# A two-layer backbone step on one core: norm sums and residual shifts on GpSimd, weight splits and modulation buffers of one stage rearranged

### What is the reference?

```python
# u = x*(1+scale)+shift with (shift, scale, gate) from the conditioning
# x <- LayerNorm(ALPHA*x + gate*f(u)), four times; f in this order:
#   mLSTM | attention with one output projection; dense SwiGLU (D_FF = 2816);
#   bidirectional SSD mixer; top-2-of-8 SwiGLU experts
def layer_norm(x, g, b):
    xf = x.astype(jnp.float32)
    mu = xf.mean(-1, keepdims=True)
    var = jnp.mean(jnp.square(xf - mu), -1, keepdims=True)
    return ((xf - mu) * lax.rsqrt(var + EPS) * g.astype(jnp.float32) + b.astype(jnp.float32)).astype(x.dtype)

def ada_mods(cvec, w, b):                 # once a layer: the modulations
    m = jax.nn.silu(cvec) @ w + b
    return [t[:, None, :] for t in jnp.split(m, 6, axis=-1)]
```

### What does the change do?

For each norm it names the blocks whose shift moves (`SHIFTED`) and how many blocks are summed elsewhere (`SUMMED`). Blocks in `SHIFTED[ln]` get their residual shifted by POOL before z is formed, so that DVE's subtraction behind z goes away. In norms 0 and 2 POOL adds up the first six shifted blocks and their squares, and PE takes one matmul of each sum instead of six. In all norms POOL centers blocks 4 to 7 with a copy of the mean that ACT makes (`meanr`), where DVE did it. The `dt` and first `xbc` tiles are split by ACT and DVE behind down block 6, with the high parts in another place (`spare`). The last 16 modulation tiles go through four buffers (three of them in `uT`), two or three behind each of blocks 0 to 5.

```diff
+ADA_UP, ADA_TURN = 32, (0, 2, 3, 1)
+        SHIFTED = (range(2, KB), (), range(3, KB), range(2, KB))
+        SUMMED = (6, 0, 6, 0)
+        MID = KB // 2
...
+            def shifted(ln):
+                gp.wait_ge(S("dev_ready"), DEV * ln + 1)
+                for b in SHIFTED[ln]:
+                    nc.gpsimd.tensor_tensor(xT[:, b, :], xT[:, b, :], stdr[:, :], ALU.subtract) \
+                        .then_inc(S("ax_ready"), 1)
+            def summed(ln):
+                for b in range(1, SUMMED[ln]):
+                    gp.wait_ge(S("dev_ready"), DEV * ln + b + 2)
+                    step(nc.gpsimd.tensor_tensor(dsum, zT[:, 0, :] if b == 1 else dsum, zT[:, b, :], ALU.add))
+                    gp.wait_ge(S("sq_ready"), (KB + 2) * ln + b + 1)
+                    k = nc.gpsimd.tensor_tensor(sqT[:, 0, :], sqT[:, 0, :], sqT[:, b, :], ALU.add)
+                    if b + 1 < SUMMED[ln]:
+                        step(k)
+                k.then_inc(S("ax_ready"), 1)
+            def centered(ln):
+                gp.wait_ge(S("sq_ready"), (KB + 2) * (ln + 1))
+                for b in range(MID, KB):
+                    nc.gpsimd.tensor_tensor(zT[:, b, :], zT[:, b, :], meanr, ALU.subtract).then_inc(S("ax_ready"), 1)
...
-            ada_tiles(1, 2 * ADA)
-            for n, name, hi, width in ((SPLIT_DT, "dt", dthi, 1024), (SPLIT_X, "xbc", xhi[0], 2048)):
-                s = FIRST[name] % RING
-                gp.wait_ge(S("ffw_hi"), n + 1)
-                nc.gpsimd.tensor_tensor(slot_r(s)[:, 0:width], slot(s)[:, 0:width], hi.bitcast(F32), ALU.subtract) \
-                    .then_inc(S("ffw_lo"), 1)
+            ada_tiles(1, ADA_UP)
+            for n in range(ADA_UP, 2 * ADA):
+                b = ADA_TURN[n % 4]
+                if n == ADA_UP + 1:
+                    gp.wait_ge(S("up_mm"), FFB)
+                if b < 2 or n >= ADA_UP + 4:
+                    gp.wait_ge(S("ada_used"), ADA_REST + n - (1 if n == ADA_UP else 3))
+                ada_tile(1, n, b, ada_down[b])
+            centered(1)
             residual(1)
...
+                nc.scalar.activation(meanr, ps[:, 6, 0:T], ACT.Copy).then_inc(S("sq_ready"), 1)
...
-                elif b == KB - 1:
+                elif b == KB - 2:
+                    act.wait_ge(S("mods_ready"), 3)
                     act.wait_ge(*tile_ready(FIRST["dt"]))
                     nc.scalar.activation(dthi, slot(FIRST["dt"] % RING)[:, 0:1024], ACT.Copy) \
                         .then_inc(S("ffw_hi"), 1)
+                    x_split(0)
                 else:
                     root_table()
                 square(1, b)
             deviation(1)
-            x_split(0)
...
-                if b >= first:
+                if b >= first and b not in SHIFTED[ln]:
                     for k in range(0 if b == first else b, b + 1):
                         V.tensor_tensor(zT[:, k, :], zT[:, k, :], stdr[:, :], ALU.subtract) \
                             .then_inc(S("dev_ready"), 1)
...
-                    if b + 2 < KB:
+                    if b + 2 < MID:
                         center(b + 2)
...
-                if b < 5:
-                    for _ in range((3, 3, 3, 3, 4)[b]):
-                        ada1_block(0, 6, done)
+                if b < 6:
+                    for _ in range((3, 3, 2, 3, 3, 2)[b]):
+                        ada1_down(done)
                         done += 1
...
+            def sums(ln):
+                pe.wait_ge(S("ax_ready"), ax_count(ln, "summed", 1))
+                M.matmul(ps[:, 6, 0:T], onesm[:, :], dsum, start=True, stop=False)
+                M.matmul(ps[:, 7, 0:T], onesm[:, :], sqT[:, 0, :], start=True, stop=False)
...
                 if b == first:
                     first_mean(ln)
-                elif b == first + 1:
-                    moments(ln, *range(b))
-                elif b > first:
-                    moments(ln, b - 1)
-                if b == KB - 1:
-                    moments(ln, b)
+                elif SUMMED[ln] and b == KB - 2:
+                    sums(ln)
+                elif SUMMED[ln] and b == KB - 1:
+                    moments(ln, KB - 2, KB - 1)
```

More of the change, by code:

```diff
@@ L281, in build @@
         hx = Rounded("arena", RING * SLOT + xdt_end - RING * SLOT)
-        xhi, dthi = [hx.take(2048) for _ in range(2)], hx.take(1024)
+        spare_hi, dthi = rounded("spare", 0, 2048), rounded("spare", 2048, 1024)
+        ohi3, ohi4 = hx.take(2048), hx.take(2048)
+        xhi = [spare_hi, ohi4]
         cb = wb.take(T)
@@ L421, in ready, with ax_count @@
                 self.eng.wait_ge(sem, count)
-        DEV = 2 * KB + 1
+        SHIFTED = (range(2, KB), (), range(3, KB), range(2, KB))
+        SUMMED = (6, 0, 6, 0)
+        MID = KB // 2
+        DEV = 1 + KB + 1 + MID
+        def ax_count(ln, part, n=0):
+            parts = ("shifted", "summed", "centered", "residual")
+            at = 1
+            for k in range(ln + 1):
+                for name, size in zip(parts, (len(SHIFTED[k]), SUMMED[k] > 0, KB - MID, KB)):
+                    if (k, name) == (ln, part):
+                        return at + n
+                    at += size
         SPLIT_DT = FFB + KB
@@ L613, in _ @@
                 gp.dma_start(o["new_ssd"][g], snew).then_inc(S("ssd_stored"), 16)
+            shifted(2)
+            summed(2)
+            centered(2)
             residual(2)
@@ L1187, in modulate, with residual_in @@
                         after(b)
-            def residual_in(ln, b, first, z):
-                step.done(z, S("z_ready"), KB * ln + b + 1)
+            def residual_in(ln, b, parts):
+                first = 2 if ln == 2 else 1
+                if b in SHIFTED[ln]:
+                    v.wait_ge(S("ax_ready"), ax_count(ln, "shifted", b - first))
+                for grp in range(2):
+                    out, y, x, gate = parts(b, grp)
+                    z = V.scalar_tensor_tensor(out, y, gate, x, ALU.mult, ALU.add)
+                    if grp == 0:
+                        step(z)
+                if b == 0:
+                    step.done(z, S("z_ready"), ln + 1)
+                elif b in SHIFTED[ln]:
+                    z.then_inc(S("dev_ready"), 1)
+                else:
+                    step(z)
                 if b == first:
                     v.wait_ge(S("mean_mm"), 2 * ln + 1)
-                    step(V.tensor_scalar(stdr[:, :], ps[:, 6, 0:T], float(KB), None, ALU.mult))
-                if b >= first:
+                    step.done(V.tensor_scalar(stdr[:, :], ps[:, 6, 0:T], float(KB), None, ALU.mult),
+                              S("dev_ready"), DEV * ln + 1)
+                if b >= first and b not in SHIFTED[ln]:
                     for k in range(0 if b == first else b, b + 1):
@@ L1965, in after_block @@
                     first_mean(ln)
-                elif b == first + 1:
-                    moments(ln, *range(b))
-                elif b > first:
-                    moments(ln, b - 1)
-                if b == KB - 1:
-                    moments(ln, b)
+                elif SUMMED[ln] and b == KB - 2:
+                    sums(ln)
+                elif SUMMED[ln] and b == KB - 1:
+                    moments(ln, KB - 2, KB - 1)
+                elif not SUMMED[ln] and b > first:
+                    moments(ln, *(range(b) if b == first + 1 else (b - 1,)))
+                    if b == KB - 1:
+                        moments(ln, b)
             pe.wait_ge(S("cact_ready"), 1)
```

111 lines of the change are left out of this document (64 added, 47 removed).

### What does the profiler show before the change?

The page is one execution under the profiler, slowest core; times in us unless marked ns, Lnnn a source line. Parts: engine busy times, 40 slices in busy tenths (PEclk is TensorE's granted clock), DMA queues, the critical chain, the costliest instruction groups (busy, mean ns, idle before and its releaser), DMA issues.

```text
span 1761.2 us, 24446 instructions
## 1 busy us (share of the span) xinstructions
PE 1580.8 (90%) x9036; PEld 1437.7 (82%) x9036; DVE 1279.7 (73%) x1663; ACT 810.1 (46%) x1069; POOL 217.4 (12%) x234
## 2 busy tenths in 40 slices
PE   6989997899999985998998889489999999999983
PEld 6758784499999975996676689489999999999982
DVE  4868767478887868774776653758888888888864
ACT  0122221253332216543545631457777777777752
POOL 1201011020000112003331200101001011110100
PEclk9989997999999998998998989689999999999996
DMA  8534322345566531332211112649999999999932
GB/s 343 169 118 160 128 98 91 121 161 219 203 227 216 201 116 53 120 120 84 72 48 49 61 65 97 266 184 354 351 355 365 373 354 383 359 352 354 356 142 82
DMA packets 50480, 350.90 MB, mean 199 GB/s; under 512 B 6032, under 2 KB 6432, under 8 KB 22768
## 3 DMA queue, kind: packets, MB, share of 16 engines
q1 hardware_dynamic: 31392, 278.88, 41.4%
q0 software_dynamic: 18592, 69.61, 11.9%
q10 hardware_dynamic: 432, 1.57, 0.3%
HBM read 336.01 MB, written 14.03 MB: 199 GB/s over the span
## 4 chain that ended last, share of the span: by engine, by line
PE 69%; DVE 18%; issue 5%; DMA 4%; ACT 4%; DVEq 0%; SPq 0%; POOLq 0%; POOL 0%; ACTq 0%
PE ps L2496 27%; PE ps L2206 22%; PE ps L1992 3%; DVE arena_r L1757 2%; PE ps L2183 2%; DMA zT<-in_w_adav 2%; PE ps L2340 2%; PE ps L1940 2%; DMA spare<-in_w_adav 1%; DVE ps L1114 1%; DVE zT L1227 1%; DVE arena_r L1484 1%; DVE arena L1114 1%; PE ps L1954 1%; PE ps L1958 1%
## 5 line engine op out<-in xcount | busy, mean ns | idle before, releaser
L1757 DVE TENSOR_TENSOR arena_r<-arena,arena_r 128x2816 fp32r<-128x2816 f32 x132 | 406.0, 3089 | 58.7 <-ACT arena_r L1009 57.4
L2496 PE MATMUL ps<-arena_r,uT_r 128*128 128x352 f32 (+1 forms) x1188 | 366.5, 308 | 0.0
L1009 ACT ACTIVATE arena_r<-arena 128x2816 fp32r<-128x2816 f32 x132 | 337.3, 2556 | 43.9 <-PE ps L2496 43.9
L2496 PE MATMUL ps<-arena_r,zT_r 128*128 128x352 f32 x1408 | 346.7, 327 | 0.6 <-DVE uT_r L1849 0.6
L2206 PE MATMUL ps<-sqT_r,arena_r 128*128 128x384 f32 x1054 | 282.7, 344 | 21.7 <-DVE uT_r L1549 13.2
L2496 PEld LDWEIGHTS ps<-arena_r,zT_r 128*128 128x128 f32 x1408 | 247.6, 189 | 1.0 <-DVE uT_r L1849 1.0
L2496 PEld LDWEIGHTS ps<-arena_r,uT_r 128*128 128x128 f32 x1188 | 224.1, 189 | 0.0
L2206 PEld LDWEIGHTS ps<-sqT_r,arena_r 128*128 128x128 f32 x1054 | 195.1, 191 | 26.2 <-issue 21.1
L2206 PE MATMUL ps<-uT_r,arena_r 128*128 128x384 f32 x552 | 188.6, 342 | 0.0
L2496 PE MATMUL ps<-arena_r,spare_r 128*128 128x256 f32 x968 | 176.1, 284 | 3.0 <-DVE arena_r L1757 3.0
L2206 PE MATMUL ps<-arena_r,arena_r 128*128 128x384 f32 x848 | 162.5, 346 | 10.8 <-DVE arena_r L1664 5.1
(11 more groups left out here) (425 smaller groups left out, 2386.7 us busy)
## 6 DMA issues: line engine op xcount, KB each, us to landing
arena<-in_w_moe SPq DMA_DIRECT2D x132, 1408.0 KB, 8.1
arena<-in_w_up SPq DMA_DIRECT2D x22, 1024.0 KB, 4.9
zT<-in_w_adav POOLq DMA_DIRECT2D x40, 512.0 KB, 4.6
spare<-in_w_adav POOLq DMA_DIRECT2D x24, 512.0 KB, 4.9
arena<-in_w_xbc SPq DMA_DIRECT2D x12, 1024.0 KB, 4.8
arena<-in_w_down SPq DMA_DIRECT2D x8, 1408.0 KB, 6.3
sqT<-in_w_adav POOLq DMA_DIRECT2D x16, 512.0 KB, 3.8
arena<-in_w_z SPq DMA_DIRECT2D x8, 1024.0 KB, 4.8
```

What stands on the lines that cost most here:

```text
L1009: nc.scalar.activation(whi[s % PAIRS], slot(s % MRING), ACT.Copy) \
L1757: V.tensor_tensor(wlo[s % PAIRS], slot(s % MRING), whi[s % PAIRS].bitcast(F32), ALU.subtract) \
L2496: m = M.matmul(out, a, b, start=first and n == 0, stop=last and n == 2)
```

### How long did it take before?

| what | value |
|---|---|
| median of three runs | 1760.69 us (1758.88 to 1761.11) |
| profiled execution, its own time | 1762.86 us |
| its span in the profile | 1761.2 us |
| PE busy | 1580.8 us, 90% |
| DVE busy | 1279.7 us, 73% |
| ACT busy | 810.1 us, 46% |
| POOL busy | 217.4 us, 12% |
| mean granted TensorE clock | 0.944 of full speed |

### Did it help?

The kernel now needs 1.7% less time.

| kernel | median of runs | ratio to before, 95% interval |
|---|---|---|
| before | 1760.90 us (1758.88 to 1764.68) | |
| changed | 1730.57 us (1728.33 to 1732.53) | 0.9825 [0.9803, 0.9847] |
| changed, measured again in a later group | 1735.39 us (1724.59 to 1739.80) | 0.9844 [0.9813, 0.9875] |

A forecast was written before the change was run, and what follows sets the result against it. PE was taken as the bound, 69% of the chain, partly waiting for DVE; 12.9 + 1.0 + 10.7 + 3.5 + 3.3 = 31.4 us off 1760.7 gave 1729.3 us, range 1724 to 1742.

The forecast's parts named there:

- Sums on POOL: Norms 0 and 2: ten moment matmuls fewer on PE in each, 6.45 us each, 12.9 us in all.
- signs of being right: Listed trace signs; the one meant here: POOL's 128x384 instructions near 0.8 us.
- The line through 128x512 and 128x2048: POOL's time for 128x384, from rows of 1.044 and 4.49 us: 0.76 us, taken as 0.8.
- room: Norm 0: 19.6 us for POOL's 16 instructions before PE needs the sums, 1.2 us each.
- all issued by then: Norm 0: the six DMA issues ahead of POOL's shifts in its queue were claimed to be over already.
- Shift: DVE's subtraction behind the last z leaves the path: 0.5 us each in norms 0 and 2, 0 in norm 3.
- Down stage: Four buffers end DVE's waits for modulation loads that hold up PE: 10.7 us, ends 4 and 10.7.
- Weight splits: Norm 1: without POOL's split the first multiplication goes from 4.01 back to 0.55 us, 3.5 us.
- Centering: Norm tails: four subtractions off DVE, 0.7 us each in norms 0 to 2, 1.2 in norm 3, 3.3 together.
- The rivals: Engines in each other's way 0.13, down stage stays late 0.11, sums don't pay 0.07, slower 0.04.
- POOL and DVE do get in each other's way: Norm 0 and the tails: POOL instructions take 1.37 us beside busy DVE, gain only 18.4 us, 1742 us; chance 0.13.
- the fear: Norms: POOL, starved by dense DVE work, sets the pace; 1789 us at 2.5 us an instruction; chance 0.04.

The follow-up runs named there:

- sums_norm1: Changed kernel with norm 1's residual shift (blocks 2 to 7) and sums of its first six blocks also on POOL; 1734.86 us, ratio 0.9844.
- old_turns: Changed kernel, still with four buffers, with the old number of modulation tiles behind the down blocks (3, 3, 3, 3, 4); 1732.52 us.
- tiles_last: Changed kernel with the up stage's last two modulation tiles behind the last hidden block instead of one ahead of it; 1727.12 us, ratio 0.9818.

### Why was the prediction right, point by point?

*Sums on POOL.* Forecast 12.9 us, shown 12.7 by putting them back. The step that was off is POOL's time: 0.98 to 1.03 us an instruction, not 0.8, so this one of the signs of being right did not come. The line through 128x512 and 128x2048 was the wrong row to lean on; the 128x512 row taken whole (1.04) was nearly exact. With 1.0 us, some 0.07 us between instructions and 2 us behind a weight split, norm 0 uses 19.21 us of a room of 19.15, which the sum put at 19.6. The forecast room of several us was not there, and that the term came out right is luck: the bound was just kept. Nor were the six DMA issues "all issued by then"; they held the first shift back by some 0.4 us. Norm 2 had 3.3 us left (POOL done at 1061.61, `sums` at 1064.91).

*Shift.* Forecast 1.0, shown 1.13 + 0.54 = 1.7 us. Missed was that POOL's sums start earlier when z needs no shift behind it. Norm 3: nothing, as forecast. Its first two shifts on DVE do take 1.83 us beside POOL (1.02 on their own), but PE's sixteen moments hide it.

*Down stage.* Forecast 10.7, measured 75.86 - 65.14 = 10.72 us from block 3 on. The size was right; the cause was put too narrowly. The working had both numbers (12.6 us of DVE work with three tiles, 9.9 with two), but the term was given to the four buffers alone. The runs show that either half would have done, and that 6.75 us of the 10.7 come back when both are undone. What makes up the other 4 us, a longer wait for a load and the lower clock behind it, no run gives to a part of the change.

*Weight splits.* Forecast 3.5, shown 3.54 us by undoing it, 3.41 between before and changed. (The multiplication of the earlier trace rows ends at 663.89 + 4.01 = 667.90, 0.42 us behind POOL's instruction and not with it; the reading that it waited stands.)

*Centering.* Forecast 3.3, shown 4.6 us in the tails. The mis-sized term is the 0.7 us in norms 0 to 2, where 1.06 to 1.18 came; norm 3's 1.2 was 1.30. Whether the gains in the tails of norms 0 to 2 reach the end isn't shown, since the stages behind them vary by more.

*What was not forecast:* PE's gap at the end of the up stage and 1.57 us at the lower clock behind it, 3.2 us in the first profile. The parts, 12.7 + 1.7 + 10.7 + 3.5 + 4.6 = 33.2 us, less these 3.2, are 30.0 us; the span fell by 30.4. But 10.7 is the difference between the kernels; with the 6.75 us that come back by undoing, it is 26. (Parts undone one by one need not add up: norm 0 gained 6.78 us between the kernels, and its two undone parts show 6.24 and 1.13.) That the total came within 1.3 us of the forecast is partly luck: the errors of the terms have both signs, and the later median is 6 us above the forecast.

*The rivals.* POOL and DVE do get in each other's way. In norms 0 and 2 sums of POOL that met a weight split took 2.9 to 3.1 us, and the room of the projections, just enough in norm 0, hid that; in the tails it costs some 0.04 us at the first multiplications. `sums_norm1` shows that the fear was well founded: with splits and modulation tiles on DVE the same edit turns a gain of 6.45 us into a loss of 4.3. The Trainium skill (SBUF — State Buffer, section "Who interferes with whom") calls the access that DVE and GpSimd share an exclusive lock. The 4.01 us split and the 3.75 us sum agree, each about its own time plus what was left of the other's (3.09 + 1.0 and 1.0 + 2.9).

### What carries over to other kernels?

Work that PE does beside its main matmuls is worth its full step in a stage where PE has no gap, and POOL can take it over if DVE is mostly idle there; beside dense two-input DVE work the two engines lengthen each other, and PE ends up waiting for both. Count POOL's room with the nearest whole row, not with a line drawn below it, and look at what its queue holds ahead of the first instruction. Where two edits remove one wait, undo each alone and both together before the gain is given to one of them.

### What was not expected of the hardware?

The same instructions run at two paces. TensorE in 50 us of the up stage (window: us, PE busy and instructions, granted clock, DMA share, GB/s), in the changed kernel and in `old_turns`, which is the same program up to there:

```profile
400.00:450.00 50.00, 50.00 (x285) 1.00 0.60 220
```

```profile
400.00:450.00 50.00, 50.00 (x290) 1.00 0.59 220
```

Both are at full granted clock (2.4 GHz) and without a gap, yet three matmuls take 0.530 us in one execution and 0.521 in the other; without the idle time at its end the stage takes 188.1 to 189.5 us where the count is 285, and 184.7 to 186.1 where it is 290 or 291. Which of the two it is does not go with the edits. What decides it is open.

The idle time ahead of the down stage costs more than itself. In the executions with gaps of 2.2 to 4.8 us the two blocks behind it took 24.7 to 25.9 us, in those with 1.2 to 2.1 us 23.15 to 23.18. The granted clock over the ten us around the gap, in the changed kernel, then in `tiles_last`:

```profile
536.00:546.00 10.00, 6.44 (x28) 0.83 0.81 300
```

```profile
535.00:545.00 10.00, 9.63 (x55) 1.00 0.42 149
```

After the longer gap part of the work runs at 1.2 GHz, after the shorter one all of it at 2.4. What decides between the two these runs do not show.
